# A per-block scratch layout replaced by plain row-major scratch in a one-core encoder layer

## The chip, the cores and the metric

The kernel runs on one core of a Trainium2 chip. The metric is the device time of one execution in microseconds (us); lower is better. Before the change the median of three runs is 3043.36 us.

## The reference

One layer of a streaming encoder in fp32, for a prompt of 2048 tokens and 8 running streams of 16 new tokens each (2176 rows of width 1024). A projection gives queries, keys and values of two groups of 8 heads of 64:

```python
oa = fox_fn(qa, ka, va, logf)      # group A: causal, bias C[t]-C[s] from forget gates
ob = band_fn(qb, kb, vb)           # group B: own chunk and the 8 before it, relative bias
oa = rmsnorm(oa.reshape(oa.shape[:-2] + (WIDTH_A,)), gain_out_a)
ob = rmsnorm(ob.reshape(ob.shape[:-2] + (WIDTH_B,)), gain_out_b)
mix = jnp.concatenate([oa, ob], axis=-1) @ w_out
x = x + rmsnorm(mix, norm_mix_post)
hf = rmsnorm(x, norm_ffn_pre)
ff = (jax.nn.silu(hf @ w_gate) * (hf @ w_up)) @ w_down
x = x + rmsnorm(ff, norm_ffn_post)
```

The softmax divides each head's output row by the sum of its exponentials.

## The kernel before, in words

Four stages run one after another, each a block of programs for the engines with its own semaphores, and a stage begins when all engines have ended the one before: `front` (first norm and projection), `attend`, `mix_out` (group norms, output projection, residual, second norm) and `feed_forward`. Products in fp32 are made of three: each operand is split into a high part and a low rest (`wh`/`wl`, `oh`/`ol`).

**`attend`** works through 144 jobs in the order of `JOBS`: 64 of group A, then 64 of group B with 16 jobs of the streams in between. A prompt job is a pair of heads `p` (0 to 7) and a block `i` of 128 queries (0 to 15). Scores of job n+2, transposes of job n and value products of an earlier job alternate on TensorE. The exponential (L1218) leaves the sum of each row in one column of the tile `sums`. A job's output, 128 features of the pair by 128 tokens, not yet divided by the sums, is copied to one of four buffers `os_` (L1382; L1379 for streams) and stored by SP into the scratch tensor `mixT` (L834; L831 for streams). At the end `sums` is transposed in two halves of 128 columns (L1165), inverted (L1387) and stored as `recips`, 256 rows of 128 numbers (L932).

The helper `mixed` lays `mixT` out by blocks of 128 tokens: the elements of block `i` are contiguous (512 KB), in it each partition has 4 KB, and in those the 8 head pairs follow each other with 128 tokens each. `recips` has its rows in the order block, half of the pair `e`, pair. So what one block of the next stage needs is one contiguous piece in both.

**`mix_out`** works through 17 blocks `x` of 128 tokens (16 of the prompt, one of the streams). For each block:

- SP loads `o` from `mixT` (`load_o`, L1518, 512 KB), in three buffers, and `rs` from `recips` (`load_recips`, L1527, two loads of 256 KB, each spread over 64 partitions), in two buffers. The last block has no `rs`.
- POOL multiplies `o` by `rs` in place (`scaled`, L1661).
- ACT rounds it to `oh` (L1583), DVE makes the rest `ol` (L1742), ACT squares it (L1589), and TensorE multiplies with `wh` and `wl` (L1717 to L1719), 48 products of 128x512.
- Then follow the norms, the residual with `xr` (loaded at L1532), the store of `x1` (L1565), and 8 transposes of the next hidden row, stored as `hT` (L1568).

At its start SP issues, in this order: `o` 0, `g_mix`, weight slices 0 to 3 of `w_out` (L1548), `o` 1, `rs` 1, `xr` 0, two gains, then slices 4 to 7, each once a slice's buffer is free, then `o` 2, `rs` 2. `rs` 0 is issued by ACT (L1619). ACT rounds slices 0 to 3 (L1623), then block 0's `o`, then slices 4 and 5, squares block 0, and slices 6 and 7; DVE makes their low rests (L1799). In the first block TensorE waits for each slice of weights as it comes. When `x` is 10, SP also issues the loads ahead for `feed_forward` (L1539, L1541, 3.9 MB).

Of the kernel before, what the change touches and what calls it, by code (L numbers as in the profile page):

```python
# [12 lines left out]
P = 128  # L13
D = 1024
KD = D // P
SEQ = 2048
NB, NQ = 8, 16
PAST_A, PAST_B = 1024, 512
TOK = SEQ + NB * NQ
NT = TOK // P  # L20
H, HD = 8, 64
GW = H * HD
# [14 lines left out]
class Mem:  # L37
# [16 lines left out]
    def clear_sems(self):  # L54

        with self.nc.Block() as block:

            @block.gpsimd
            def _(pool):
                for s in self.sems:  # L60
                    pool.sem_clear(s)


def mixed(t):

    a = t["mixT"]
    return bass.AP(a.tensor, a.offset, [[P * D, NT], [D, P], [P, KD], [1, P]])


def after(eng, sem, value):  # L70
# [491 lines left out]
QB = SEQ // P  # L562
# [23 lines left out]
def is_stream(n):  # L586
    return JOBS[n][0] == "stream"


def stream_keys(s):  # L590
    return NKB if s >= NB else NKA


def job_tiles(n):

    kind, p, i = JOBS[n]
    if kind == "stream":
        return list(range(stream_keys(p) + 1))
    return list(range(max(0, i - 4) if kind == "band" else 0, i + 1))
# [57 lines left out]
def attend(nc, t, keep, neg_c, recips):  # L657
# [11 lines left out]
    CH = GW // P  # L669
# [3 lines left out]
    NPT, NSX, NOS, NRAW = 3, 3, 4, 3  # L673
# [6 lines left out]
    def by_dve(G, x):  # L680
        return x == 1 and not LONG[G]
# [5 lines left out]
    def exps_after(n):  # L687

        if not LONGS[n]:
            return 0, len(job_groups(n)) - 1  # L690
        return LONGS[n][0], LONGS[n][1 if len(LONGS[n]) > 1 else 0]

    with ExitStack() as ctx:
        m = Mem(nc, ctx, "att", keep)
# [9 lines left out]
        sx = [m.sb(f"sx{u}", [P, 2, SEQ]) for u in range(NSX)]  # L704
        pts = [m.sb(f"pts{u}", [P, 2, 4, P]) for u in range(NPT)]
        ot = m.sb("ot", [P, P])
        sums = m.sb("sums", [P, QB, 2, KD])
        stream_sums = [m.sb(f"stream_sums{u}", [P, 1]) for u in range(2)]
        os_ = [m.sb(f"os{u}", [P, P]) for u in range(NOS)]
        nm = [m.sb(f"nm{u}", [P, 2]) for u in range(NSX)]  # L710
        rc = m.sb("rc", [P, 1])
        eye = m.sb("eye", [P, P])
# [27 lines left out]
        s_os = [m.sem(f"o_stored{u}") for u in range(NOS)]  # L740
# [24 lines left out]
        def first_splits(n):  # L765
            return [2 * n + 2, 2 * n + 3] if n < 3 else []

        def last_of(n, g):
            return g == len(job_groups(n)) - 1

        def slot_count(n, g):

            k = len(job_groups(n)[g])
            return -(-k // 2) if is_stream(n) else k

        def evicted(eng, n):

            streams = sum(is_stream(x) for x in range(n + 1))
            if is_stream(n):
                eng.wait_ge(s_es, streams)  # L780
            else:
                eng.wait_ge(s_ev, n + 1 - streams)
# [16 lines left out]
        with nc.Block() as block:  # L799

            @block.sync
            def _(sp):
# [23 lines left out]
                def store(n):  # L826
                    kind, p, i = JOBS[n]
                    evicted(sp, n)
                    if kind == "stream":
                        band, b = divmod(p, NB)  # L830
                        sp.dma_start(mixed(t)[QB, :, band * CH:(band + 1) * CH, b * NQ:(b + 1) * NQ],  # L831
                                     os_[n % NOS][:, 0:CH * NQ].rearrange("p (c t) -> p c t", c=CH)).then_inc(s_os[n % NOS], 16)
                        return
                    sp.dma_start(mixed(t)[i, :, p, :], os_[n % NOS][:]).then_inc(s_os[n % NOS], 16)  # L834

                def load_queries():
                    sp.wait_ge(s_tr, T0[WIDE])
# [68 lines left out]
                for n in range(NJOB):  # L906
                    kind, p, i = JOBS[n]
# [20 lines left out]
                    if kind != "stream" and p + 1 < NPAIR and 2 <= i < 10:  # L928
                        load_raw(8 * (p + 1) + i - 2)
                store(NJOB - 1)  # L930
                sp.wait_ge(s_rc, 1)
                sp.dma_start(recips.rearrange("(u p) q -> p u q", p=P), inverse).then_inc(s_rd, 16)  # L932
# [103 lines left out]
            def _(pe):  # L1036
# [124 lines left out]
                def turn_sums():  # L1161
                    pe.wait_ge(s_ex, E0[NJOB])
                    pe.wait_ge(s_bi, 2 * S0[NJOB])
                    for u in range(2):
                        last = nc.tensor.transpose(S[0][0][:, u * P:(u + 1) * P],  # L1165
                                                   sums[:, u * QB // 2:(u + 1) * QB // 2].rearrange("p i e k -> p (i e k)"), eye[:])
                    last.then_inc(s_st, 1)

                pe.wait_ge(s_pool, 4)
# [20 lines left out]
            @block.scalar  # L1190
            def _(act):
                def split_high(x):
                    p, c = x // 8, CHUNKS[x % 8]
                    u = p % 2
                    cs = slice((c % 4) * 512, (c % 4 + 1) * 512)
                    act.wait_ge(s_raw[x % NRAW], 16 * (x // NRAW + 1))
                    if c < 4:
                        nc.scalar.activation(kh[u][:, cs], raw[x % NRAW][:], ACT.Copy).then_inc(s_hi, 1)
                    else:
                        nc.scalar.activation(qh[u][:, cs], raw[x % NRAW][:], ACT.Copy, scale=SCALE).then_inc(s_hi, 1)  # L1200

                def exps(n, e):
                    if is_stream(n):
                        if e == 1:
                            return
                        act.wait_ge(s_bi, 2 * S0[n + 1])
                        w = stream_keys(JOBS[n][1]) * P + NQ
                    else:
                        act.wait_ge(s_bi, 2 * (S0[n + 1] - 1) + e + 1)
                        w = len(job_tiles(n)) * P  # L1210
                    kind, p, i = JOBS[n]
                    if kind == "stream":
                        if p >= 2:
                            act.wait_ge(s_iv, p - 1)
                        total = stream_sums[p % 2][:]
                    else:
                        total = sums[:, i, e, p:p + 1]
                    nc.scalar.activation(sx[n % NSX][:, e, :w], sx[n % NSX][:, e, :w], ACT.Exp, bias=nm[n % NSX][:, e:e + 1],  # L1218
                                         scale=-1.0, accum_out=total).then_inc(s_ex, 1)

                def copy(n, g, x):
                    G = T0[n] + g
                    if by_dve(G, x):
                        return
                    k = slot_count(n, g)
                    act.wait_ge(s_tr, G + 1)
                    if G >= NPT:
                        act.wait_ge(s_pv, G - NPT + 1)
                    nc.scalar.activation(pts[G % NPT][:, :, 0:k, 64 * x:64 * x + 64],  # L1229
                                         pt[x][:].rearrange("p (e j q) -> p e j q", e=2, q=64)[:, :, 0:k, :], ACT.Copy).then_inc(s_ca, 1)  # L1230

                for x in range(2):
                    split_high(x)
                for e in range(2):
                    exps(0, e)
                for what, n, g in ORDER:
                    if what == "turn":
                        more = n + 1 < NJOB
                        for x in range(2):
                            copy(n, g, x)  # L1240
                        for e in range(2):
                            if more and g == exps_after(n)[e]:
                                exps(n + 1, e)
                        if last_of(n, g):
                            for x in first_splits(n):
                                split_high(x)
# [215 lines left out]
def mix_out(nc, t, sems, later, ahead, recips):  # L1462
# [4 lines left out]
    with ExitStack() as ctx:  # L1467
        m = Mem(nc, ctx, "mix", None)
# [6 lines left out]
        eye = m.sb("eye", [P, P])  # L1475
        ones = m.sb("ones", [P, 2])
        power = m.sb("power", [P, 2])
        o = [m.sb(f"o{u}", [P, KD, P]) for u in range(3)]
        rs = [m.sb(f"rs{u}", [P, KD, P]) for u in range(2)]
# [16 lines left out]
        h = [m.sb(f"h{u}", [P, D]) for u in range(2)]  # L1496
# [13 lines left out]
        with nc.Block() as block:  # L1510

            @block.sync
            def _(sp):
                def load_o(x):
                    if x >= 3:
                        sp.wait_ge(s_ol, x - 2)
                        sp.wait_ge(s_sq, x - 2)
                    sp.dma_start(o[x % 3][:], mixed(t)[x]).then_inc(l_o[x % 3], 16)  # L1518

                def load_recips(x):  # L1520
                    if x * P >= SEQ:
                        return
                    if x >= 2:
                        sp.wait_ge(s_on, x - 1)
                    for e in range(2):
                        rows = recips[(2 * x + e) * KD:(2 * x + e + 1) * KD, :]
                        sp.dma_start(rs[x % 2][64 * e:64 * e + 64], rows[None].to_broadcast([64, KD, P])).then_inc(l_r[x % 2], 16)  # L1527

                def load_x(x):
                    if x >= 3:  # L1530
# [47 lines left out]
            def _(act):  # L1578
# [36 lines left out]
                    nc.scalar.activation(h[x % 2][:], x1[x % 3][:], ACT.Copy, scale=r2[x % 2][:, 0:1]).then_inc(s_h, 1)  # L1615

                for e in range(2):
                    rows = recips[e * KD:(e + 1) * KD, :]
                    act.dma_start(rs[0][64 * e:64 * e + 64], rows[None].to_broadcast([64, KD, P])).then_inc(l_r[0], 16)  # L1619
                act.wait_ge(s_g, 16)  # L1620
                for k in range(KD):
                    act.wait_ge(l_w[k % NW], 16 * (k // NW + 1))
# [962 lines left out]
```

## Time and profile before

| | |
|---|---|
| median of the runs | 3043.36 us (3043.16 to 3046.7) |
| the profiled execution | 3043.16 us |
| its span | 3041.4 us |
| mean granted TensorE clock | 0.978 |
| TensorE busy | 2851.2 us (94%) |
| VectorE busy | 1633.1 us (54%) |
| ScalarE busy | 1200.8 us (39%) |
| GpSimd busy | 757.5 us (25%) |
| DMA | 285539 packets, 384.75 MB, 127 GB/s over the span |

The span runs from the first to the last instruction; the profiled execution is 1.8 us longer than it. PE is TensorE, PEld its weight loads, DVE VectorE, ACT ScalarE, POOL GpSimd, SP the engine that issues most transfers. `attend` ends at about 1302 us of the span, `mix_out` at about 1550.

### The profile page before, as it was taken

Reading aid. Unit: us, or ns where it says so; the run is one execution under the profiler, and the core shown is the slowest. Engines: PE = TensorE matmul, PEld = TensorE weight load, DVE = VectorE, ACT = ScalarE, POOL = GpSimd, SP = SyncE. Lnnn points to the kernel's source line nnn. Section 1 sums busy time; section 2 is a strip of 40 time slices with the busy share of each in tenths; the row PEclk is TensorE's granted clock in tenths of the full one; section 3 lists DMA queues with packets and bytes.
Section 4 is the critical chain, followed back from the end, with each engine's and each line's share of the span. In section 5 each row is a group of like instructions: output and inputs, shape, how many; then the busy total and the mean of one; then the engine's idle time right before and its main releaser. Section 6 shows DMA issues by size and latency. Waiting matters only on the chain. (4 is left out here: it accounts for less than half of the span.)

```text
span 3041.4 us, 54881 instructions
## 1 busy us (share of the span) xinstructions
PE 2851.2 (94%) x22143; PEld 2556.2 (84%) x22143; DVE 1633.1 (54%) x2945; ACT 1200.8 (39%) x2080; POOL 757.5 (25%) x683
## 2 busy tenths in 40 slices
PE   7999999979999789969959999999999999999998
PEld 7999999957777666758859999999999997887887
DVE  6222121166667556657767767776776662224443
ACT  5330000057777556745533334333433342223221
POOL 0000000055344123023334434544443330000000
PEclk9999999989999999989979999999999999999999
DMA  5322212152212997466724232332233435335553
GB/s 167 96 71 79 75 61 75 48 164 80 68 29 57 277 284 230 146 214 214 233 75 143 100 111 94 138 108 101 88 113 104 136 120 145 97 97 171 167 165 119
DMA packets 285539, 384.75 MB, mean 127 GB/s; under 512 B 24472, under 2 KB 211112, under 8 KB 273512
## 3 DMA queue, kind: packets, MB, share of 16 engines
q1 hardware_dynamic: 284984, 379.68, 39.6%
q8 instruction: 177, 2.90, 0.4%
q10 hardware_dynamic: 304, 1.57, 0.2%
q14 instruction: 74, 0.61, 0.1%
HBM read 291.91 MB, written 89.28 MB: 125 GB/s over the span
## 5 line engine op out<-in xcount | busy, mean ns | idle before, releaser
L1229 ACT ACTIVATE att_pts<-att_pt 128x384 f32<-128x384 f32 (+3 forms) x472 | 209.6, 483 | 201.4 <-PE att_pt L1113 187.9
L1218 ACT ACTIVATE att_sx<-att_sx,att_nm 128x640 f32<-128x640 f32 (+17 forms) x272 | 264.8, 980 | 6.9 <-DVE att_nm L1352 6.9
L1113 PEld LDWEIGHTS att_pt<-att_eye,att_sx 64*128 64x128 f32 x3296 | 130.6, 140 | 128.3 <-ACT att_pts L1229 68.9
L79 PE MATMUL frt_pz<-frt_xhi,frt_hi 128*128 128x448 f32 (+1 forms) x640 | 230.5, 360 | 0.0
L81 PE MATMUL frt_pz<-frt_xhi,frt_lo 128*128 128x448 f32 (+1 forms) x640 | 230.5, 360 | 0.0
L80 PE MATMUL frt_pz<-frt_xlo,frt_hi 128*128 128x448 f32 (+1 forms) x640 | 230.1, 359 | 0.0
L1113 PE MATMUL att_pt<-att_eye,att_sx 64*128 64x64 f32 x3296 | 169.0, 232 | 64.8 <-ACT att_pts L1229 23.6
L1151 PE MATMUL att_po<-att_pts,att_vv 128*64 128x128 f32 x3296 | 217.8, 279 | 0.0
L514 DVE TENSOR_TENSOR frt_shared<-frt_pz,frt_rb 128x448 f32<-128x448 f32 (+1 forms) x80 | 48.9, 612 | 313.5 <-PE frt_pz L81 313.5
L1151 PEld LDWEIGHTS att_po<-att_pts,att_vv 128*64 128x64 f32 x3296 | 178.4, 138 | 44.5 <-ACT att_pts L1229 25.6
L79 PE MATMUL frt_pv<-frt_hi,frt_xhi 128*128 128x256 f32 (+1 forms) x544 | 157.6, 290 | 20.0 <-DVE frt_lo L446 15.7
L2155 PE MATMUL ffn_z<-ffn_hh,ffn_wl 128*128 128x362 f32 (+1 forms) x528 | 173.1, 328 | 0.0
L2152 PE MATMUL ffn_z<-ffn_hh,ffn_wh 128*128 128x362 f32 (+1 forms) x528 | 173.1, 328 | 0.0
L2154 PE MATMUL ffn_z<-ffn_hl,ffn_wh 128*128 128x362 f32 (+1 forms) x528 | 172.2, 326 | 0.0
L80 PE MATMUL frt_pv<-frt_lo,frt_xhi 128*128 128x256 f32 (+1 forms) x544 | 154.8, 285 | 0.0
L81 PE MATMUL frt_pv<-frt_hi,frt_xlo 128*128 128x256 f32 (+1 forms) x544 | 154.5, 284 | 0.0
L2343 DVE TENSOR_TENSOR ffn_wl<-ffn_tr,ffn_wh 128x2048 fp32r<-128x2048 f32 x66 | 152.8, 2316 | 0.8 <-ACT ffn_wh L2209 0.8
L370 ACT ACTIVATE frt_hi<-frt_raw,frt_gain 128x256 fp32r<-128x256 f32 x96 | 41.4, 497 | 270.4 <-DMA frt_raw<-in_w_slab 270.4
L2371 DVE TENSOR_TENSOR ffn_al<-ahead_first,ffn_ah 128x2816 fp32r<-128x2816 f32 x32 | 99.0, 3093 | 81.9 <-ACT ffn_ah L2251 80.6
L2209 ACT ACTIVATE ffn_wh<-ffn_tr 128x2048 fp32r<-128x2048 f32 x66 | 126.0, 1910 | 20.6 <-POOL ffn_tr L2080 20.6
L2117 POOL TENSOR_TENSOR ffn_rr<-ffn_vv,ffn_power 128x1 f32<-128x1 f32 x17 | 9.3, 548 | 498.4 <-DVE ffn_vv L2391 498.4
L1717 PE MATMUL mix_py<-mix_wh,mix_oh 128*128 128x512 f32 x272 | 111.0, 408 | 22.8 <-DVE mix_ol L1742 20.5
(306 smaller groups left out, 8264.2 us busy)
## 6 DMA issues: line engine op xcount, KB each, us to landing
ahead_first<-mid_act SPq DMA_DIRECT2D x68, 704.0 KB, 6.7
ahead_second<-in_w_gu SPq DMA_DIRECT2D x33, 1024.0 KB, 5.3
ffn_wr<-in_w_gu SPq DMA_DIRECT2D x33, 1024.0 KB, 5.3
att_raw<-out_zT SPq DMA_DIRECT2D x64, 256.0 KB, 4.2
att_bb<-in_cache_ak SPq DMA_DIRECT2D x16, 1024.0 KB, 11.0
att_bb<-in_cache_av SPq DMA_DIRECT2D x16, 1024.0 KB, 10.1
mid_act<-ffn_ao SPq DMA_DIRECT2D x44, 362.0 KB, 2.5
out_zT<-frt_shared SPq DMA_DIRECT2D x64, 224.0 KB, 1.9
```

Source lines behind the costliest of these rows:

```text
L79: nc.tensor.matmul(out, a_hi(k), b_hi(k), start=(k == 0), stop=False)
L80: nc.tensor.matmul(out, a_hi(k), b_lo(k), start=False, stop=False)
L81: last = nc.tensor.matmul(out, a_lo(k), b_hi(k), start=False, stop=(k == kk - 1))
L1113: last = nc.tensor.transpose(pt[x][:, to:to + 64], sx[n % NSX][r, e, c:c + P], eye[r, r])
L1151: last = nc.tensor.matmul(po[n % 2][r, 0:P], vv[u][:, kt, r], pts[G % NPT][:, e, j, :], start=(g == 0 and j == 0), stop=(g == len(groups) ...
L1218: nc.scalar.activation(sx[n % NSX][:, e, :w], sx[n % NSX][:, e, :w], ACT.Exp, bias=nm[n % NSX][:, e:e + 1], scale=-1.0, accum_out=total).t ...
L1229: nc.scalar.activation(pts[G % NPT][:, :, 0:k, 64 * x:64 * x + 64], pt[x][:].rearrange("p (e j q) -> p e j q", e=2, q=64)[:, :, 0:k, :], A ...
L2152: nc.tensor.matmul(out, high[:, k, :], hh[x][:, k, :w], start=(k == 0 and not more), stop=False, skip_group_check=True)
L2154: nc.tensor.matmul(out, high[:, k, :], hl[x][:, k, :w], start=False, stop=False, skip_group_check=True)
L2155: last = nc.tensor.matmul(out, low[:, k, :], hh[x][:, k, :w], start=False, stop=end, skip_group_check=True)
L2209: nc.scalar.activation(wh[n % 2][:, 1:], tr[:], ACT.Copy).then_inc(ht, 1)
L2343: nc.vector.tensor_tensor(wl[n % 2][:, 1:], tr[:], f32(wh[n % 2][:, 1:]), ALU.subtract).then_inc(lt, 1)
```

## The change

Both scratch tensors get a plain layout. `mixT` becomes a row-major matrix of 1024 features by 2176 tokens, so a store writes 128 rows of 512 B at a pitch of 8704 B (before: 4096 B), and `load_o` reads for each partition 8 runs of 512 B in place of one of 4 KB. `sums` is ordered head first, block last, and so are the rows of `recips`; `load_recips` then reads for each of 64 partitions 8 runs of 512 B that lie 16 KB apart, in place of one run of 4 KB. The helper `mixed` goes. Bytes, buffers, order of issue, waits and all arithmetic stay.

```diff
-def mixed(t):
-
-    a = t["mixT"]
-    return bass.AP(a.tensor, a.offset, [[P * D, NT], [D, P], [P, KD], [1, P]])
...
-        sums = m.sb("sums", [P, QB, 2, KD])
+        sums = m.sb("sums", [P, 2 * H, QB])
...
-                        sp.dma_start(mixed(t)[QB, :, band * CH:(band + 1) * CH, b * NQ:(b + 1) * NQ],
+                        rows = t["mixT"][band * GW:(band + 1) * GW, SEQ + b * NQ:SEQ + (b + 1) * NQ]
+                        sp.dma_start(rows.rearrange("(c p) t -> p c t", p=P),
                                      os_[n % NOS][:, 0:CH * NQ].rearrange("p (c t) -> p c t", c=CH)).then_inc(s_os[n % NOS], 16)
...
-                    sp.dma_start(mixed(t)[i, :, p, :], os_[n % NOS][:]).then_inc(s_os[n % NOS], 16)
+                    sp.dma_start(t["mixT"][p * P:(p + 1) * P, i * P:(i + 1) * P], os_[n % NOS][:]).then_inc(s_os[n % NOS], 16)
...
-                                                   sums[:, u * QB // 2:(u + 1) * QB // 2].rearrange("p i e k -> p (i e k)"), eye[:])
+                                                   sums[:, u * H:(u + 1) * H, :].rearrange("p h i -> p (h i)"), eye[:])
...
-                        total = sums[:, i, e, p:p + 1]
+                        total = sums[:, 2 * p + e, i:i + 1]
...
-                    sp.dma_start(o[x % 3][:], mixed(t)[x]).then_inc(l_o[x % 3], 16)
+                    sp.dma_start(o[x % 3][:], t["mixT"][:, x * P:(x + 1) * P].rearrange("(k p) t -> p k t", p=P)).then_inc(l_o[x % 3], 16)
...
-                        rows = recips[(2 * x + e) * KD:(2 * x + e + 1) * KD, :]
-                        sp.dma_start(rs[x % 2][64 * e:64 * e + 64], rows[None].to_broadcast([64, KD, P])).then_inc(l_r[x % 2], 16)
+                        rows = bass.AP(recips.tensor, recips.offset + e * SEQ + x * P, [[0, 64], [2 * SEQ, KD], [1, P]])
+                        sp.dma_start(rs[x % 2][64 * e:64 * e + 64], rows).then_inc(l_r[x % 2], 16)
...
-                    rows = recips[e * KD:(e + 1) * KD, :]
-                    act.dma_start(rs[0][64 * e:64 * e + 64], rows[None].to_broadcast([64, KD, P])).then_inc(l_r[0], 16)
+                    rows = bass.AP(recips.tensor, recips.offset + e * SEQ, [[0, 64], [2 * SEQ, KD], [1, P]])
+                    act.dma_start(rs[0][64 * e:64 * e + 64], rows).then_inc(l_r[0], 16)
```

## Rows read from the trace of the kernel before

**Rows 1.** The page: span, busy time and share of each engine, transfers.

```profile
span 3041.4 us, 54881 instructions
...
PE 2851.2 (94%) x22143; PEld 2556.2 (84%) x22143; DVE 1633.1 (54%) x2945; ACT 1200.8 (39%) x2080; POOL 757.5 (25%) x683
...
DMA packets 285539, 384.75 MB, mean 127 GB/s; under 512 B 24472, under 2 KB 211112, under 8 KB 273512
```

**Rows 2.** Stretches: length, busy time per engine, PEclk, DMA share, GB/s.

```profile
1305.00:1310.00 5.00, 0.00 (x0) 0.00 (x0) 0.00 (x0) 0.00 (x0) 0.12 (x1) 0.50 0.88 225
...
1330.00:1340.00 10.00, 9.66 (x35) 7.72 (x35) 6.65 (x9) 3.65 (x5) 4.00 (x2) 0.74 0.97 275
...
1350.00:1370.00 20.00, 20.00 (x100) 16.76 (x99) 14.77 (x17) 11.78 (x16) 8.26 (x8) 1.00 0.75 228
1450.00:1470.00 20.00, 20.00 (x100) 16.79 (x100) 16.46 (x19) 10.37 (x15) 7.72 (x7) 1.00 1.03 362
```

**Rows 3.** The view of waits, 1290 to 1520 us: total, times, longest.

```profile
PE mix_py L1717 <- DVE mix_ol L1742: 20.5, 1, 20.5
ACT mix_wh L1623 <- DMA mix_wr<-in_w_out: 19.5, 2, 13.7
...
POOL mix_o L1661 <- DMA mix_rs<-mid_recips: 13.9, 2, 7.5
```

**Rows 4.** The timeline to 1345 us: start, duration, instruction, idle time before.

```profile
1312.64 2.35 POOL L1661 TENSOR_TENSOR mix_o<-mix_o,mix_rs 128x1024 f32<-128x1024 f32 x1 [7.52 <-DMA mix_rs<-mid_recips]
1313.16 4.93 ACT L1623 ACTIVATE mix_wh<-mix_wr,mix_g_mix 128x1024 fp32r<-128x1024 f32 x4 [13.74 <-DMA mix_wr<-in_w_out]
...
1316.10 3.92 SPq L1548 DMA_DIRECT2D mix_wr<-in_w_out  x4
1318.00 1.04 ACT L1583 ACTIVATE mix_oh<-mix_o 128x1024 fp32r<-128x1024 f32 x1
...
1320.90 0.76 PE L1717 MATMUL mix_py<-mix_wh,mix_oh 128*128 128x512 f32 x1 [20.55 <-DVE mix_ol L1742]
...
1324.82 2.43 ACT L1623 ACTIVATE mix_wh<-mix_wr,mix_g_mix 128x1024 fp32r<-128x1024 f32 x2 [5.78 <-DMA mix_wr<-in_w_out]
...
1327.34 0.50 PE L1717 MATMUL mix_py<-mix_wh,mix_oh 128*128 128x512 f32 x1 [1.56 <-DVE mix_wl L1799]
```

**Rows 5.** Packets of 5 to 11, 1317 to 1320 and 1322 to 1328 us.

```profile
DMA packets 3404, 1.67 MB, mean 279 GB/s; under 512 B 332, under 2 KB 3396, under 8 KB 3396
...
DMA packets 210, 0.72 MB, mean 240 GB/s; under 512 B 34, under 2 KB 34, under 8 KB 210
...
DMA packets 672, 2.46 MB, mean 410 GB/s; under 512 B 71, under 2 KB 71, under 8 KB 672
```

**Rows 6.** Loads of x and `xr`; issues for x; `rs` landings.

```profile
frt_shared<-in_xT SPq DMA_DIRECT2D x17, 512.0 KB, 4.4
...
mix_xr<-in_x SPq DMA_DIRECT2D x17, 512.0 KB, 4.2
...
L179 SPq DMA_DIRECT2D frt_shared<-in_xT x17: 550/552/3026, 1.3 to 89.0; - x17
...
DMA to landing us min/median/max: 4.1/6.9/12.7
```

**Rows 7.** The timeline from 1457 us: `rs` of block 14 and its users.

```profile
1458.36 1.09 SPq L1527 DMA_DIRECT2D mix_rs<-mid_recips  x2
...
1477.24 2.39 POOL L1661 TENSOR_TENSOR mix_o<-mix_o,mix_rs 128x1024 f32<-128x1024 f32 x1
...
1489.49 2.39 POOL L1661 TENSOR_TENSOR mix_o<-mix_o,mix_rs 128x1024 f32<-128x1024 f32 x1
...
1486.53 1.06 ACT L1583 ACTIVATE mix_oh<-mix_o 128x1024 fp32r<-128x1024 f32 x1 [0.39 <-PE mix_py L1719]
```

**Rows 8.** Waits, 1026 to 1300 us, and the large stores of `mixT`.

```profile
DVE att_os L1382 <- DMA mid_mixT<-att_os: 10.4, 5, 3.1
...
mid_mixT<-att_os SPq DMA_DIRECT2D x128, 64.0 KB, 1.8
```

## The prediction, made before the changed kernel was run

> **What bounds the kernel now.** I read the page first, for the share of each engine [rows 1]: TensorE is busy 94% of the span, so a change counts where TensorE stands idle and nowhere else. The change touches what the attention stage leaves in memory and what the output projection (the mix stage) reads, so I next read a table of stretches around that seam [rows 2]. The reader is to see two regimes. From 1305 to 1340 us the 16 DMA engines are full (shares 0.88 and 0.97) while TensorE starts cold at 0.50 of its clock, which is 1.2 GHz. From 1350 us on TensorE is busy 20.00 of 20 us at 1.00 (2.4 GHz) and DMA has room (0.75). The view of waits for the same stretch [rows 3] names three things that are waited for at the seam: the weights of the projection (ACT, 19.5 us), the first two pairs of `o` and `rs` (POOL, 13.9 us), and behind both TensorE (20.5 us). POOL waits for `rs` 2 times in 17, both at the start.
>
> The timeline gives the order [rows 4]. Weight slice 0 is there at 1313.16; ACT rounds slices 0 to 3 and only then, at 1318.00, rounds `o` of block 0; TensorE starts at 1320.90. Slice 4 is issued at 1316.10 and reaches ACT at 1324.82. TensorE, out of slices, waits 1.56 us and goes on at 1327.34. So the stage opens with two gates, both of the DMA queue's throughput: slice 0, behind one pair of `o` and `rs`; and slice 4, behind two pairs, because `o` 1 and `rs` 1 are issued before it.
>
> **The change part by part.**
>
> *Loads of `o`* (17 of 512 KB). A partition's 4 KB run becomes 8 runs of 512 B at a pitch of 8704 B. The first stage loads x in exactly that shape: 512 KB in 512-byte runs from rows of 8704 B. Its loads land in 4.4 us at the median; those of `xr`, 512 KB in 4 KB runs, in 4.2 us [rows 6]. That is one price, +0.2 us. The other comes from the rate with the engines full [rows 5]: 410 GB/s with 4 KB runs, 279 GB/s where the loads of x stand two and three deep. 0.524 MB take 1.28 us at the first and 1.88 us at the second: +0.6 us. At the seam the queue is full, so I take +0.6, and keep 0.2 as the low end.
>
> The Trainium skill's page "DMA: Bandwidth & Descriptors" (Specifications) gives 512 B as the smallest transfer that still runs at line rate. By that rule this part would cost 0 and the sum would be that of the first rival; the two rates of [rows 5] speak against it, and they decide.
>
> *Loads of `rs`* (32 of 256 KB). Each spreads one source over 64 partitions. The 4 KB row becomes 8 runs of 512 B that lie 16 KB apart. Today a stretch of these loads moves 240 GB/s, not 410, at the same run length [rows 5], so reading one place for 64 partitions sets the pace. A pair is 0.524 MB: 2.18 us. No row shows a broadcast in 512-byte runs. Bound below: the spread ends the collision and only the short runs cost, 279 GB/s, 1.88 us, -0.3 us. Bound above: both penalties multiply, 240 x 279 / 410 = 163 GB/s, 3.21 us, +1.03 us. I take 0, because the nearest row is the broadcast's own: short runs alone would allow 279, more than the 240 that it has.
>
> *On the path.* Gate one shifts by one pair, 0.6 + 0 us. Gate two shifts by two pairs, 1.2 us (bounds: 2 x (0.2 - 0.3) = -0.2; 2 x (0.6 + 1.03) = +3.3). They do not add: TensorE has 1.56 us of waiting ahead of slice 4, which swallows the first 0.6. So +1.2 us. Slack elsewhere: `o` and `rs` of block 0 are ready at 1314.99 (POOL starts at 1312.64 [rows 3, 4] and takes 2.35 us) and not used until 1318.00, 3 us of cover. In the steady part the longest queue is behind the early loads of the next stage, near 1450 us, share 1.03 [rows 2]. There `rs` of block 14 is issued by 1459.45, POOL uses it at 1477.24 and ACT takes the product at 1486.53 [rows 7]. Even the longest landing of any `rs` load, 12.7 us [rows 6], leaves 5.1 us before POOL and a further 6.9 us between POOL and ACT. Uncovered, one pair's 0.6 us for each of 17 blocks would cost 10 us. Per block DMA is busy about 0.75 x 12.25 us (the distance from block to block) = 9.2 us; 0.6 more makes 9.8, still below 12.25.
>
> *Issuing.* The `o` issue becomes three-dimensional like the loads of x, which take 0.55 us of SP each, and once 3.0 us [rows 6], so the queue can also stall on many small runs. What stands behind it is slice 4's issue, which waits for a buffer until 1316.10 anyhow and whose data comes 8.7 us later. Cost 0; uncovered, 0.55 us for each of two loads, or the 3.0 us of a stall.
>
> *Stores of `mixT`* (128 of 64 KB, 16 of 32 KB). Number and length of the runs stay; the row pitch goes from 4096 to 8704 B. The large ones land in 1.8 us at the median [rows 8]. VectorE waited for them 5 times, 10.4 us in all, each time for a small store of the streams, whose bytes wait behind 1 MB loads of cached keys and values; neither those loads nor the stores' bytes change. I take 0. For bounds, a landing that is 0.35 us longer or shorter each of the 5 times is 1.8 us either way.
>
> *`sums` and `recips`.* The exponential's running sum goes to another column, the two transposes read the same 128 columns, the store of `recips` is unchanged: 0 from either side.
>
> Sum: span 3041.4, plus 1.8 outside it (the profiled execution took 3043.16), plus 1.2 = 3044.4. The median of the runs is 3043.36, 0.2 higher than that execution. I predict **3044.5 us**. A change under 0.2% (6.1 us) is about what a measurement of this kernel cannot tell from none.
>
> **The rivals.**
>
> *Nothing at all (3043.3).* The short runs cost the 0.2 us of the landings and the spread of `rs` gives 0.3 back. For it: the landings of x and `xr` [rows 6]. Against it: 279 against 410 GB/s just where the queue is full.
>
> *The broadcast breaks down (slower, 3050 and more).* Runs 16 KB apart collide harder than one 4 KB row, in the first two pairs. At the product of both penalties, gate two shifts 3.3 us. TensorE's pause ahead of slice 4 grows from 1.56 to 4.9 us, and its clock may then have to climb again. Between 1330 and 1340 us it was granted only 0.74 [rows 2], after the pause, which cost 0.26 x 10 = 2.6 us; a second such stretch adds 2.6. Together +5.9, 3049.1. It decides (over 6.1 us) from a pair that takes about 0.1 us longer still, under some 158 GB/s, or without the clock from 2.18 + 2.45 us, 113 GB/s. For it: a broadcast at 4 KB already loses 170 GB/s of 410. Against it: the bytes read from the source are the same, and spread wider.
>
> *The clock alone (3041 to 3047).* The pauses at the seam move by a microsecond, and with them the stretch of lower clock between 1330 and 1340: 2.6 us less or more.
>
> *The stores gain (3040).* If the wider pitch made the stores land sooner, the most to be had is the 10.4 us that VectorE waited, of which TensorE saw a part. Against it: those waits end when megabytes ahead of the store have passed.
>
> **How the numbers follow.** Forecast (shift of 0.3 to 3 us) 0.5; nothing 0.2; the clock alone 0.1; broadcast breakdown 0.16, three quarters of it over 6.1 us; stores gain or something like it 0.04. Range: low 3041.0 (nothing, less one low-clock stretch of 2.6), high 3050.5 (the breakdown's 3049.1 and a microsecond of stores). Slower by over 0.2%: 0.12 and 0.03 for a stall that I have not seen, 0.15. Faster by over 0.2%: needs store gain and clock together, 0.05. Within: 0.80.
>
> **What would show it.** Packets rise by 17 x 896 + 32 x 448 = 29,568, from 285,539 to about 315,100. `o` lands later by 0.2 to 0.6 us at the median. ACT reaches slice 4 near 1326 in place of 1324.82, TensorE resumes near 1328.5, and from 1350 us it is again busy 20 of 20 us. POOL still waits for `rs` only twice. I am wrong if a stretch of `rs` loads falls clearly below 240 GB/s, if POOL waits for `rs` in the steady part, if the granted clock at the seam is another, or if the attention stage before 1300 us changes its length.

## The result, and the profile after

The changed kernel takes 3095.72 us (median of 4 runs, 3092.82 to 3100.56) against 3043.26 us before (4 runs). The ratio is 1.0172, with a 95% interval of 1.0154 to 1.0190: slower by 52 us, where 3044.5 was forecast and 3041.0 to 3050.5 given as the range.

The page of the changed kernel, the rows that answer to [rows 1]:

```profile
span 3084.8 us, 54881 instructions
...
PE 2858.7 (93%) x22143; PEld 2556.8 (83%) x22143; DVE 1608.8 (52%) x2945; ACT 1199.3 (39%) x2080; POOL 762.0 (25%) x683
...
DMA packets 315107, 384.75 MB, mean 125 GB/s; under 512 B 24472, under 2 KB 244904, under 8 KB 303080
```

The packets are as many as forecast, the bytes are the same, and TensorE is busy for 7.5 us more. The span is 43.4 us longer; the profiled execution took 3086.56 us, less than the other four runs of this kernel, so what follows accounts for 43 of the 52 us. Up to the mix stage nothing is lost: it begins at 1302.34 us and not at 1304.40, 2.1 us earlier, which lies within the spread of the kernels below (1300.2 to 1307.6). The stretches that answer to [rows 2], and one more:

```profile
1305.00:1310.00 5.00, 0.00 (x0) 0.00 (x0) 0.00 (x0) 0.00 (x0) 0.00 (x0) 0.50 0.39 110
1330.00:1340.00 10.00, 2.22 (x6) 1.07 (x5) 2.57 (x2) 3.90 (x4) 2.34 (x1) 0.67 0.98 348
1350.00:1370.00 20.00, 20.00 (x96) 16.66 (x95) 8.81 (x15) 9.92 (x15) 7.70 (x7) 1.00 0.73 136
1450.00:1470.00 20.00, 17.77 (x85) 14.04 (x84) 9.57 (x17) 7.54 (x11) 4.30 (x5) 1.00 0.54 171
1500.00:1520.00 20.00, 15.33 (x72) 11.95 (x70) 7.55 (x12) 6.50 (x9) 3.62 (x4) 1.00 0.96 284
```

Between 1305 and 1310 us the DMA engines are busy for 0.39 in place of 0.88. Later, where before TensorE worked 20.00 of 20 us (from 1500 to 1520 us too), it stands idle for 2.2 and 4.7 us. The waits of the whole stage (total, times, longest) say for what:

```profile
POOL mix_o L1656 <- DMA mix_rs<-mid_recips: 115.4, 16, 16.9
...
DVE mix_ht L1768 <- DMA mid_hT<-mix_ht: 60.7, 9, 15.3
...
ACT mix_wh L1618 <- DMA mix_wr<-in_w_out: 33.5, 4, 20.1
...
PE mix_py L1712 <- DVE mix_ol L1737: 27.0, 1, 27.0
...
PE mix_ph L1692 <- ACT mix_h L1610: 18.7, 3, 10.5
...
PE mix_py L1712 <- DVE mix_wl L1794: 8.1, 2, 7.8
```

POOL now waits for `rs` 16 times and not twice [rows 3], and VectorE waits 60.7 us for the store of `hT`, which it never did: the whole queue is late, not one load. The loads of `o` and `rs`, and SP's issues of `rs` (min/median/max in ns):

```profile
mix_o<-mid_mixT SPq DMA_DIRECT2D x17, 512.0 KB, 13.3
...
mix_rs<-mid_recips SPq DMA_DIRECT2D x30, 256.0 KB, 14.6
...
L1522 SPq DMA_DIRECT2D mix_rs<-mid_recips x30: 693/3624/9872, 1312.7 to 1525.0; - x30
```

`rs` lands 14.6 us after its issue, against 6.9 [rows 6], and one issue takes up to 9.9 us of SP. Two stretches in which hardly anything but `rs` moves, 1322 to 1328 and 1342 to 1346 us, against 240 GB/s in [rows 5]:

```profile
DMA packets 612, 0.30 MB, mean 51 GB/s; under 512 B 17, under 2 KB 612, under 8 KB 612
...
q1 hardware_dynamic: 612, 0.30, 17.8%
...
DMA packets 346, 0.17 MB, mean 43 GB/s; under 512 B 9, under 2 KB 346, under 8 KB 346
...
q1 hardware_dynamic: 346, 0.17, 16.6%
```

102 and 86 packets a microsecond, 51 and 43 GB/s, while the engines are busy for a sixth of the time. Here a packet takes some 28 ns of its engine (0.178 x 16 engines x 6 us / 612), and most of the time lies between packets. At these rates a pair of `rs` loads, 1024 such runs, takes 10 to 12 us, where 2.18 were counted.

The start, in answer to [rows 4]:

```profile
1316.95 2.35 POOL L1656 TENSOR_TENSOR mix_o<-mix_o,mix_rs 128x1024 f32<-128x1024 f32 x1 [13.89 <-DMA mix_rs<-mid_recips]
1317.42 3.64 ACT L1618 ACTIVATE mix_wh<-mix_wr,mix_g_mix 128x1024 fp32r<-128x1024 f32 x3 [20.06 <-DMA mix_wr<-in_w_out]
...
1325.24 0.76 PE L1712 MATMUL mix_py<-mix_wh,mix_oh 128*128 128x512 f32 x1 [26.95 <-DVE mix_ol L1737]
...
1326.49 4.53 SPq L1543 DMA_DIRECT2D mix_wr<-in_w_out  x4
...
1335.96 2.43 ACT L1618 ACTIVATE mix_wh<-mix_wr,mix_g_mix 128x1024 fp32r<-128x1024 f32 x2 [12.33 <-DMA mix_wr<-in_w_out]
...
1338.48 0.80 PE L1712 MATMUL mix_py<-mix_wh,mix_oh 128*128 128x512 f32 x1 [7.78 <-DVE mix_wl L1794]
```

Slice 0 is there 4.3 us later and slice 4 is 11.1 us later (1335.96 against 1324.82); TensorE's pause ahead of slice 4 is 7.78 us, not 1.56. Counted from the stage's own start, the two slices are 6.3 and 13.2 us later. From 1340 to 1350 us TensorE is granted 0.60 where it had 1.00, so part of what follows is a lower clock. To follow the rest I take ACT's rounding of `o`, once a block. Blocks 7 and 13, before and after; after, also block 14, which stands in [rows 7] for before:

```profile
1400.76 1.06 ACT L1583 ACTIVATE mix_oh<-mix_o 128x1024 fp32r<-128x1024 f32 x1 [0.39 <-PE mix_py L1719]
...
1474.28 1.06 ACT L1583 ACTIVATE mix_oh<-mix_o 128x1024 fp32r<-128x1024 f32 x1 [0.39 <-PE mix_py L1719]
```

```profile
1414.76 1.05 ACT L1578 ACTIVATE mix_oh<-mix_o 128x1024 fp32r<-128x1024 f32 x1
...
1503.17 1.04 ACT L1578 ACTIVATE mix_oh<-mix_o 128x1024 fp32r<-128x1024 f32 x1
...
1528.16 1.04 ACT L1578 ACTIVATE mix_oh<-mix_o 128x1024 fp32r<-128x1024 f32 x1
```

Block 7 is 14.0 us late (16.1 from the stage's start), and that comes from the start: block 3 is 14.9 us late already. Up to block 7 the delay does not grow, presumably because what was loaded ahead still covers it. From block 7 to 13 a block takes 14.7 us in place of 12.25, which adds 14.9. At block 14, where the loads ahead for the next stage (3.9 MB) stand in the same queue, 12.7 more come on top: 41.6. Before, the distance there was 12.25 us like the others, so there was room for them. The last part adds about 2.

### The profile page after: what moved, and what is told of

Read it like the earlier page. It is cut to its first block and busy times, and to the rows that moved or that the text cites. A ratio compares the mean times of both kernels' runs of the same rounds, so it can differ in the third digit from the quotient of the medians.

```text
span 3084.8 us, 54881 instructions
## 1 busy us (share of the span) xinstructions
PE 2858.7 (93%) x22143; PEld 2556.8 (83%) x22143; DVE 1608.8 (52%) x2945; ACT 1199.3 (39%) x2080; POOL 762.0 (25%) x683
## 6 DMA issues: line engine op xcount, KB each, us to landing
att_bb<-in_cache_ak SPq DMA_DIRECT2D x16, 1024.0 KB, 11.1
```

## The experiments

Times are medians; a ratio is to the kernel before in the same session, with its 95% interval.

**Which of the two layouts.** e1 takes the changed kernel and gives `sums` and `recips` their old order; e2 takes the kernel before and gives them the new one.

```diff
 e1 (against the changed kernel)
-        sums = m.sb("sums", [P, 2 * H, QB])
+        sums = m.sb("sums", [P, QB, 2, KD])
...
-                        rows = bass.AP(recips.tensor, recips.offset + e * SEQ + x * P, [[0, 64], [2 * SEQ, KD], [1, P]])
+                        rows = recips[(2 * x + e) * KD:(2 * x + e + 1) * KD, :]
 e2 (against the kernel before): the same lines the other way
```

> The row-major mixT alone; sums and recips keep the order of before, so rs is again one run of 4 KB. Theory R (the rs loads are the cause: in the changed kernel a stretch with nothing but rs packets moves about 45 GB/s where 4 KB runs moved 240): 3043 to 3046 us, what my own sum gave for mixT. Theory O (the short runs of o and the stores share in it): at least 15 us over before, 3058 or more.

> The new order of sums and recips alone; mixT stays laid out by blocks, so o is again one run of 4 KB. Theory R: nearly the whole loss, 3085 to 3096 us. Theory O: a part only, 3060 to 3080. Theory Q (the DMA queue is full only with both together, as the loads of one block then no longer fit into its 12.25 us): less than two thirds of the loss, under 3078.

e1: 3046.57 us against 3045.93, ratio 0.9997 [0.9988, 1.0007]. `mixT` in short runs costs nothing that can be measured, by itself; theory O falls with that. e2: 3070.85 us, ratio 1.0083 [1.0068, 1.0098]. So `recips` is what costs, but alone it costs half: theory R missed its number for e2, theory Q had it (O's number for e2 fits as well), and the two layouts do not simply add. In e2 the same waits are there, smaller:

```profile
POOL mix_o L1661 <- DMA mix_rs<-mid_recips: 87.6, 14, 15.4
...
PE mix_ph L1697 <- ACT mix_h L1615: 16.2, 2, 8.4
...
mix_rs<-mid_recips SPq DMA_DIRECT2D x30, 256.0 KB, 14.9
```

The short runs of `o` do cost a little rate. From 1328 to 1329.2 us of e1 nothing else moves, with the engines full:

```profile
DMA packets 816, 0.42 MB, mean 348 GB/s; under 512 B 0, under 2 KB 816, under 8 KB 816
```

At 348 GB/s a load of `o` takes 1.51 us, against 1.28 at 410.

**Is it the pitch, or the shared short run?** e3, e7 and e8 keep the changed kernel and only place the rows of `recips` 160, 132 or 256 elements apart in place of 128, in the store and the loads. e4, e9 and e10 take the kernel before and place them 192, 1024 or 2048 elements apart, which makes 8 short runs out of its one run of 4 KB.

```diff
-    recips = nc.dram_tensor("mid_recips", (2 * H * QB, P), F32, kind="Internal").ap()
+    recips = nc.dram_tensor("mid_recips", (2 * H * QB, 132), F32, kind="Internal").ap()
...
-                        rows = bass.AP(recips.tensor, recips.offset + e * SEQ + x * P, [[0, 64], [2 * SEQ, KD], [1, P]])
+                        rows = bass.AP(recips.tensor, recips.offset + (e * QB + x) * 132, [[0, 64], [2 * QB * 132, KD], [1, P]])
```

> The changed kernel, with the rows of recips 640 B apart, so that the 8 runs of an rs load lie 20 KB apart in place of 16 KB. Theory P (the power of two sends all 8 runs to one place of the memory): rs pairs back near 240 GB/s, 3044 to 3050 us. Theory S (short runs that 64 partitions share are slow at any pitch): no gain, 3085 to 3100 us.

> The kernel before, both orders kept, with the rows of recips 768 B apart: rs is 8 runs of 512 B within 6 KB. Theory P (the 16 KB): as before, 3042 to 3047 us. Theory S (short shared runs at any pitch): like the recips order alone, 3080 to 3096 us, with the rs packets again near 90 a microsecond.

> The changed kernel with the rows of recips 528 B apart: the runs of an rs load lie 16.5 KB apart. If half a kilobyte is enough to leave the power of two: 3043 to 3050 us. If the places of the memory are coarser than that: still 3070 us or more.

> The changed kernel with the rows of recips 1 KB apart: the runs lie 32 KB apart. Theory P (a power of two or a multiple of 16 KB sends the runs to one place): as slow as the change or slower, 3085 us or more. If only 16 KB itself were special: 3043 to 3055 us.

> The kernel before, orders kept, with the rows of recips 4 KB apart: an rs load is 8 runs of 512 B at a pitch of 4 KB. If the memory gives the same place to addresses 16 KB apart only, 4 KB steps go round several places: 3040 to 3050 us. If any power of two from 4 KB up does it: 3065 us or more, as with the new order of recips alone (ratio 1.0083).

> The same with the rows of recips 8 KB apart. Half as many places as at 4 KB: if the penalty grows with the pitch, between before and the order of recips alone, 3045 to 3065 us; if only 16 KB and its multiples count, 3040 to 3050 us.

The times come from several sessions, in which the kernel before took 3043.26 to 3045.93 us, so compare the ratios.

| kernel | pitch of the 8 runs | `mixT` | `rs` lands after (median us) | time (us) | ratio |
|---|---|---|---|---|---|
| before | one run of 4 KB | blocks | 6.9 | 3043.26 | 1 |
| e4 | 768 B | blocks | 6.7 | 3043.25 | 0.9991 [0.9982, 1.0001] |
| e9 | 4 KB | blocks | 8.9 | 3049.04 | 1.0017 [1.0008, 1.0027] |
| e10 | 8 KB | blocks | 17.8 | 3106.82 | 1.0202 [1.0188, 1.0216] |
| e2 | 16 KB | blocks | 14.9 | 3070.85 | 1.0083 [1.0068, 1.0098] |
| changed | 16 KB | rows | 14.6 | 3095.72 | 1.0172 [1.0154, 1.0190] |
| e7 | 16.5 KB | rows | 6.5 | 3042.42 | 0.9992 [0.9982, 1.0001] |
| e3 | 20 KB | rows | 6.7 | 3047.41 | 1.0005 [0.9995, 1.0015] |
| e8 | 32 KB | rows | 15.0 | 3098.85 | 1.0178 [1.0164, 1.0192] |

Theory S falls with e4, e3 and e7: the same short runs, shared by 64 partitions, land as fast as the one long run. Half a kilobyte more of pitch takes the whole loss away (e7, just under its range). 8, 16 and 32 KB are slow, 4 KB is a little slow. No multiple of 8 KB that is not a power of two was run (24 KB, say), so the table does not tell which of the two properties it is. e10 was outside both of its ranges: 8 KB costs more than 16 KB does with the same `mixT`, and no run tells why. One more thing differs: in e10 each load starts at a multiple of 64 KB from the tensor's start, in e2 the start address moves on by 512 B from block to block. And the slowness looks different. From 1326 to 1330 us of e10 the engines are busy for 85% and still move 37 GB/s, so a packet takes some 180 ns:

```profile
DMA packets 301, 0.15 MB, mean 37 GB/s; under 512 B 10, under 2 KB 301, under 8 KB 301
...
q1 hardware_dynamic: 301, 0.15, 84.8%
```

The issue rows of e7 and of e10, where the columns are size and median to landing:

```profile
mix_rs<-mid_recips SPq DMA_DIRECT2D x30, 256.0 KB, 6.5
```

```profile
mix_rs<-mid_recips SPq DMA_DIRECT2D x30, 256.0 KB, 17.8
```

**Must the runs be shared?** e5 lets each partition read its own runs at the same pitch of 16 KB, from another tensor.

```diff
-                        rows = bass.AP(recips.tensor, recips.offset + e * SEQ + x * P, [[0, 64], [2 * SEQ, KD], [1, P]])
+                        rows = bass.AP(t["zT"].tensor, t["zT"].offset + e * SEQ + x * P, [[2 * SEQ * KD, 64], [2 * SEQ, KD], [1, P]])
```

> The changed kernel, but each of the 64 partitions reads its own 8 runs of 512 B, still 16 KB apart, from the tensor of projected queries and keys (so the outputs are not divided by the sums; the work is the same in amount). Theory P1 (the 16 KB pitch alone is slow): 3080 us or more, rs packets again at some 90 a microsecond. Theory P2 (the pitch is slow only where 64 partitions read the same runs): 3043 to 3050 us.

3041.45 us, ratio 0.9988 [0.9979, 0.9997], just under P2's range, and the loads land in 6.3 us:

```profile
mix_rs<-out_zT SPq DMA_DIRECT2D x30, 256.0 KB, 6.3
```

Theory P2 holds: neither the pitch nor the sharing is slow, only the two together (e5 also reads another tensor, which was not tested by itself). What in the memory makes them meet was not measured. That the 8 runs then come from one place of it, and 64 readers stand in line there, is an inference; it does not say why 8 KB is worse than 16. The Trainium skill's page "DMA: Bandwidth & Descriptors" (Latency and other measured facts) reports slow copies at row pitches of 512 KiB and more that are powers of two, cured by 4 KiB of padding and not by 192 B. Here, with a shared source, 4 KB costs 0.17% and 8 KB 2.0%, and at 16 KB 512 B more were enough (e7).

**Why half the loss without `mixT`'s short runs?** e11 issues `rs` ahead of `o`. e13 is e2 with `xr` also read in short runs. e14 is the changed kernel with one `rs` load in two reading a run of 4 KB.

```diff
 e11 (blocks 1 and 2 likewise)
-                        load_o(x + 3)
                         load_recips(x + 3)
+                        load_o(x + 3)
 e13
-                    sp.dma_start(xr[x % 3][:], t["x"][x * P:(x + 1) * P, :]).then_inc(l_x[x % 3], 16)
+                    sp.dma_start(xr[x % 3][:].rearrange("p (k t) -> p k t", k=KD), t["xT"][:, :, x * P:(x + 1) * P]).then_inc(l_x[x % 3], 16)
 e14
+                        rows = bass.AP(recips.tensor, recips.offset + x * D, [[0, 64], [P, KD], [1, P]]) if e else ...
```

> The changed kernel with rs issued ahead of o for every block but 0. The change costs twice what the order of recips alone does (1.0172 against 1.0083), though mixT alone costs nothing. Theory V (short runs of o keep the 16 DMA engines in step, so that they come to the shared rs runs together; ahead of rs now come the 4 KB runs of xr, after which they come one by one): down to about 3070 us. Theory W (only the sum of the queue's work counts): no change, 3088 to 3100 us.

> The order of recips alone (ratio 1.0083), and xr also read as 512-byte runs, from the transposed input (so the residual that is added is not the right one; same bytes, same shape as o has in the changed kernel). Theory X (with the queue over its capacity any transfer in short runs costs time, whichever it is): as with mixT's short runs on top, ratio 1.014 to 1.020. Theory Y (something of mixT itself, its address or its stores): ratio stays at 1.007 to 1.010.

> The changed kernel, with one of the two rs loads of each block reading one run of 4 KB instead (rows of the wrong heads, so that half of the outputs are divided by the wrong sums). 512 shared short runs a block in place of 1024. If the queue's capacity is the mechanism, a block's loads take some 5 us less, 14.7 - 5 = under 10 us, fit into the 12.25 us again, and only the start and the loads ahead of the next stage pay: 3050 to 3065 us. If each shared run cost TensorE its share wherever it stands: half the loss, 3067 to 3073 us.

e11: 3106.33 us, 1.0200 [1.0185, 1.0214]. No gain, so theory V falls; the time is even above theory W's range. POOL now waits for `o` in place of `rs`, whichever is last in the queue:

```profile
POOL mix_o L1656 <- DMA mix_o<-mid_mixT: 117.6, 15, 16.3
...
POOL mix_o L1656 <- DMA mix_rs<-mid_recips: 15.3, 1, 15.3
```

e13: 3088.84 us, 1.0141 [1.0126, 1.0156]. `xr` in short runs adds 0.6% to e2, within theory X's range, where `mixT` in short runs adds 0.9%. So most of it goes with short runs of any load; whether the rest is `mixT`'s own is open. e14: 3049.94 us, 1.0016 [1.0007, 1.0026]. Half of the shared runs costs a tenth of the loss, a hair under what a limit of capacity was expected to give (3050 to 3065).

The distance from block to block, 7 to 13, shows the limit. In the profiles it is 12.25 us in the kernel before and in e1, 12.28 in e14, 13.1 in e2, 14.7 in the changed kernel and 15.2 in e13. From block 13 to 14 it is 12.28 in e14 and 23.1 in e2, so in e14 only the start pays. While a block's transfers fit into 12.25 us they are hidden; past it every block pays. For e2:

```profile
1417.17 1.05 ACT L1583 ACTIVATE mix_oh<-mix_o 128x1024 fp32r<-128x1024 f32 x1
...
1495.56 1.04 ACT L1583 ACTIVATE mix_oh<-mix_o 128x1024 fp32r<-128x1024 f32 x1
...
1518.61 1.04 ACT L1583 ACTIVATE mix_oh<-mix_o 128x1024 fp32r<-128x1024 f32 x1
```

The stretches 1350 to 1450 and 1450 to 1500 us, first of e14, where TensorE is busy throughout while DMA is busy for up to 0.90, then of e13, where TensorE stands idle for 3.7 and 8.2 us. The DMA share does not show the limit, as it is the lower one in e13.

```profile
1350.00:1450.00 100.00, 100.00 (x486) 83.72 (x484) 78.22 (x97) 54.60 (x76) 35.19 (x34) 1.00 0.72 205
1450.00:1500.00 50.00, 50.00 (x245) 41.91 (x244) 39.58 (x49) 26.47 (x36) 17.40 (x17) 1.00 0.90 299
```

```profile
1350.00:1450.00 100.00, 96.29 (x457) 79.54 (x456) 60.11 (x87) 48.63 (x68) 31.45 (x31) 0.98 0.63 159
1450.00:1500.00 50.00, 41.84 (x198) 33.16 (x197) 24.76 (x41) 20.31 (x29) 12.39 (x12) 1.00 0.62 167
```

Why short runs of `o` cost some 27 us in such a queue (0.9% of 3043), and not 17 x 0.6, stays open.

**The start of the stage.** e6 and e12 take the kernel before and change only what SP issues ahead of slices 4 to 7.

```diff
 e6
-                    if k == 3:
+                    if k == 5:
                         load_o(1)
                         load_recips(1)
+                    if k == 7:
                         load_x(0)
 e12
                     if k == 3:
                         load_o(1)
                         load_recips(1)
+                    if k == 7:
                         load_x(0)
```

> The kernel before; only SP's order at the start of the mix stage differs: o 1 and rs 1 are issued after weight slice 5 in place of after slice 3, xr 0 and the two gains after slice 7. If slice 4 waits for the bytes ahead of it, as I read the rows, it reaches ACT some 5 us sooner, TensorE's pause of 1.56 us ahead of it goes, and with it perhaps 2.6 us of low clock: 3039 to 3043 us where before gives 3043 to 3046. If the pause only moves to the second block: no difference.

> The kernel before; xr 0 and the two gains are issued after weight slice 7 in place of after slice 3, the pair of block 1 stays. That takes 1 MB, 2.6 us at 410 GB/s, from ahead of slice 4, and leaves the rs of block 1 ahead of slices 6 and 7, which had cost a pause of 6.3 us when it came between them. If slice 4's wait is the queue's: TensorE's pause there (1.56 us) goes and up to 2.6 us of low clock with it, 3039 to 3043 us where before gives 3043 to 3046, ratio 0.9985 to 0.9995. If the pause only moves again: 1.000.

e6: 3046.84 us, 1.0006 [0.9997, 1.0015]. Slice 4 comes at 1317.93 in place of 1324.82. Counted from the stage's start, which is 2.1 us earlier in this profile, that is 4.8 us sooner, where 5 were expected. And TensorE stands still for 6.30 us further on, at slice 6:

```profile
1317.93 1.15 ACT L1624 ACTIVATE mix_wh<-mix_wr,mix_g_mix 128x1024 fp32r<-128x1024 f32 x1 [1.44 <-DMA mix_wr<-in_w_out]
...
1331.81 0.79 PE L1718 MATMUL mix_py<-mix_wh,mix_oh 128*128 128x512 f32 x1 [6.30 <-DVE mix_wl L1800]
```

e12: 3042.32 us, 0.9991 [0.9981, 1.0001]. Slice 4 comes 2.65 us sooner, for 2.6 us of bytes taken away, and TensorE's pause ahead of it is gone. A pause of 1.02 us stands two slices further on, ahead of slice 6, whose rounding waits for no transfer but comes after ACT's square of block 0. From 1330 to 1340 us TensorE is granted 1.00 and not 0.74 [rows 2]. Time and ratio are what was expected if the wait is the queue's, but the interval just takes in no change:

```profile
1322.17 2.43 ACT L1624 ACTIVATE mix_wh<-mix_wr,mix_g_mix 128x1024 fp32r<-128x1024 f32 x2 [3.50 <-DMA mix_wr<-in_w_out]
...
1327.96 0.49 PE L1718 MATMUL mix_py<-mix_wh,mix_oh 128*128 128x512 f32 x1 [1.02 <-DVE mix_wl L1800]
...
1330.00:1340.00 10.00, 9.67 (x46) 7.72 (x46) 7.02 (x11) 5.28 (x7) 5.76 (x5) 1.00 1.02 293
```

e15 is e7 with e12's order.

> The changed layouts with the rows of recips 528 B apart (e7: 0.9992) and xr 0 and the gains issued after weight slice 7 (e12: 0.9991). If the two gains are real and add: ratio 0.998, 3037 to 3042 us where before gives 3043 to 3046, the interval clear of 1. If each was the noise of its runs: 0.9995 to 1.0005.

3041.81 us against 3044.26, ratio 0.9990 [0.9981, 0.9999]. The ratio lies between the two expectations: it is faster than the kernel before by a tenth of a per cent, which its interval only just tells from none, so whether the two gains are real and add is not shown. Against the changed kernel it gives the whole loss back.

## Why the prediction was wrong, point by point

- **What bounds the kernel; the two gates.** Right for the kernel before: e12 moved slice 4 by the bytes in front of it to within 0.2 us. But e6 and e12 show that slice 6 is the next gate, close behind.
- **Loads of `o`, +0.6 us a pair, +1.2 at the gate.** The time does not contradict it: e1 shows 0.9997 and a landing of 5.4 us against 5.3, and 1.2 us is 0.04%. But the size is off, as short runs of `o` by themselves move 348 GB/s in e1 and not 279, +0.23 us a load. The Trainium skill's page "DMA: Bandwidth & Descriptors" (Specifications) gives 512 B as enough for line rate; e1's time agrees, its 348 against 410 GB/s does not quite. In the full queue of e13 short runs did cost time.
- **Loads of `rs`, 0, at most +1.03 us a pair.** Here the prediction failed. It took the two penalties from the rows (a broadcast's 240 GB/s, the short run's 279) and their product, 163 GB/s, as the worst case. Measured: 43 to 51 GB/s, +8 to +10 us a pair; slice 4, forecast 1.2 us late, was 11.1 us late. The pitch stood in the text (16 KB) and was given no price of its own. The sentence that short runs alone would allow 279 treated the places read as interchangeable; e7 against the changed kernel shows that they are not, as the spacing of the rows is all that differs.
- **The cover in the steady part.** The sum was right in form (0.75 x 12.25 + extra, against 12.25) and its extra was 0.6 us where a pair takes 8 to 10 us more. With these it gives 17 to 19 us, past the 12.25; 14.7 were seen, presumably since some of it overlaps other transfers. This cost 27.6 of the 43.4 us, in the part of the stage where the prediction had none. The 5.1 and 6.9 us of slack hold for a late load, not for a queue that falls further behind with each block.
- **Stores, sums, issuing: 0.** The stores cost nothing: VectorE's wait for them is 10.0 us in the changed kernel, against 10.4 [rows 8], and e1 carries them. Issuing at up to 9.9 us is not a cost of the third dimension: in e1 the issue of `o` has it and takes 0.47 us at most, in e7 that of `rs` has it and takes 0.64 us at the median, against 3.6. It is the full queue seen from SP.
- **The rivals.** The broadcast that breaks down named the right load, at a chance of 0.16 and a price of 3049.1. It placed the loss in the first two pairs, which gave 14.0 of the 43.4 us; it had no term for the steady part. Its price was cut off by the product of penalties. What it held against itself, that the bytes are "spread wider", was no relief: it is with this spread that the loads are slow.

## What to carry to other kernels

When a broadcast load becomes a list of short pieces, look at the pitch between them before their length: 8, 16 and 32 KB were slow here with 64 partitions reading the same pieces, 16.5 and 20 KB were not, and the cure was four padding elements in each row of the scratch tensor. A bound made of penalties seen one by one is no bound on an access pattern that no row of the trace shows; if the pattern has a power of two in it, the range must say so. And in the steady part a transfer's cost is hidden until the queue's work per block passes the block's time: check that sum for the bad case too, since past it every block pays.

## What the runs showed of the hardware that was not expected

- 64 partitions reading the same 512-byte runs 16 KB apart get 43 to 51 GB/s, the engines being busy for 17% of the time, and at a pitch of 8 KB 37 GB/s with the engines busy for 85%. With 512 B more of pitch than 16 KB, or rows of their own, the loads land as fast as one run of 4 KB.
- Powers of two are not alike: 4 KB costs 0.17%, 8 KB 2.0% with the old `mixT`, 16 KB 0.83% with the same.
- 512-byte runs of an ordinary load move 348 GB/s with the engines full (e1), against 410 for 4 KB runs. They cost no time in a queue with room (0.9997), and 0.6 to 0.9% in one without (e13 and the changed kernel against e2).
